# Feed-forward stages that switch from the scaled h to the normed input after two of eleven pairs of weight panels

## The chip, the cores and the metric

One core of a Trainium2 chip runs the whole program. The metric is the device time of one execution in microseconds (us); lower is better. Several timed runs of a kernel are taken and their median is the time of the kernel.

## What is computed

The reference is a chain of two blocks on 256 tokens of width 1024, both two layers deep, in float32. The change touches the four feed-forward stages (FFNs) of the second block, two in each layer:

```
def rmsnorm(x, gain):
    xf = x.astype(jnp.float32)
    y = xf * lax.rsqrt(jnp.mean(xf * xf, axis=-1, keepdims=True) + NORM_EPS_2)
    return (y * gain.astype(jnp.float32)).astype(x.dtype)

def modulate(h, shift, scale):
    return h * (1.0 + scale) + shift

def swiglu(u, wg, wu, wd):
    return (jax.nn.silu(u @ wg) * (u @ wu)) @ wd
...
    for l in range(DEPTH):
        mod = (cond @ ada_w[l] + ada_b[l]).reshape(B, 3 * N_SUB, D_MODEL)[:, None]
        u = modulate(rmsnorm(h, norm_ffn1[l]), mod[:, :, 0], mod[:, :, 1])
        h = h + 0.5 * (1.0 + mod[:, :, 2]) * swiglu(u, ffn1_wg[l], ffn1_wu[l], ffn1_wd[l])
        u = modulate(rmsnorm(h, norm_mix[l]), mod[:, :, 3], mod[:, :, 4])
        ...
        h = h + (1.0 + mod[:, :, 5]) * mixed
        u = modulate(rmsnorm(h, norm_ffn2[l]), mod[:, :, 6], mod[:, :, 7])
        h = h + 0.5 * (1.0 + mod[:, :, 8]) * swiglu(u, ffn2_wg[l], ffn2_wu[l], ffn2_wd[l])
```

The hidden width is 2816. wg and wu are 1024 x 2816, wd is 2816 x 1024.

## The kernel before

**Layout.** Activations lie transposed: 128 channels on the partitions, 256 tokens in the free dimension, so a vector of width 1024 is 8 chunks. Every float32 product is made of three TensorE products in a rounded format: a value is split into a high part (hi, written by ScalarE, ACT) and the rest (lo, written by VectorE, DVE), and hi·hi, hi·lo and lo·hi are summed in PSUM (`parts`, L754 to L759: weights 128x128 stand, the activations move). Each weight panel of 1 MB comes by DMA from the SP queue into one of four raw slots, is cast by ACT into one of three split slots (`scalar_prepare`, L899) and gets its low part from DVE (`vector_prepare`, L905), and only then can TensorE (PE) use it.

**An FFN.** The 22 blocks of 128 hidden channels go in eleven pairs i = 0 to 10. A pair has a panel of wg, a panel of wu (each 256 columns wide: two halves j of 8 chunks of 3 matmuls, 48 matmuls) and, one pair later, a panel of wd that adds to four accumulators (also 48 matmuls). The order on PE is wg0, wu0, wg1, wu1, wd0, wg2, wu2, wd1, wg3 and so on.

**The scaled h.** An FFN does not wait for its norm. `scalar_raw` and `vector_raw` split h times (1 + scale) times the gain, which is the normed input but for one factor per token and the shift. The factor belongs to a column of the product, so it can be applied after it; the shift is appended as two more columns. Each matmul of wg and wu therefore moves 258 columns (tile `u_shift`). After the product, DVE multiplies the bank by the factors (`vector_pair`, L2350 for wg and L2356 for wu, 2 x 258 elements), ACT takes the Silu of the two halves with column 256 as its bias (L2117), DVE adds the bias to the wu half and multiplies (L2361, two instructions), ACT makes the high part of the hidden values (L912, tile `y`) and DVE the low part (L916). The factors are known while wu0 is on PE.

**The order.** All engines run one list of steps (class `Order`) in that order, each engine taking of each step what is its own, and each engine works its queue strictly in order: a wait in front holds up all that stands behind it. `use` of a panel puts the preparation of the panel two places later into the list ahead of the panel's own step. `modulate` steps are DVE dot products (L885) of the matrices behind mod; they come after a wg and a wu step, one each. Of the normed input, tile `u`, the mixers between the FFNs already make use (`vector_modulated`, L2375 and L2381, `scalar_modulated`, L2138): DVE scales h by coefficient and factor into a work tile, ACT adds the shift and writes the high part, DVE the low part.

Of the kernel before, what the change touches and what calls it, by code (L numbers as in the profile page):

```python
# [18 lines left out]
F32 = mybir.dt.float32  # L19
# [42 lines left out]
PAIRS = FC // 2  # L62
PLACES = HIDDEN_BLOCKS // 2
# [5 lines left out]
U_ROW = 384  # L69
# [102 lines left out]
class Order:  # L172
# [259 lines left out]
    def feed_forward(self, n, l, at):  # L432
# [207 lines left out]
class Program:  # L640
# [1254 lines left out]
    def tensor_pair(self, key, j):  # L1895

        pe, u, (hi, lo, _, _) = self.pe, self.b["u_shift"], self.panel(key)
        name, l, i = key
        tag = ("ffn" + name[-1], l)
        if j == 0:  # L1900
# [16 lines left out]
        if j == 1 and not alternate:  # L1917
            last.then_inc(*self.filled.inc(("bank", key, 0), ("read", key)))
# [25 lines left out]
    def scalar_second(self):  # L1944
        act, b = self.act, self.b
        for what, *at in self.steps:
# [9 lines left out]
            elif what == "shifts":  # L1956
                name, l, shift = at
                if before := self.tag_before(name, l):
                    act.wait_ge(self.filled, ("read", ("wu" + before[0][-1], before[1], PAIRS - 1)))
                act.wait_ge(self.dve_wrote, ("coefficients", name, l))  # L1960
                self.scalar_hi(b["u_shift"][:, :, 0, T:T + 2], self.shifts(l, shift), ("shifts", (name, l)))
            elif what == "raw":
                self.scalar_raw(*at)
            elif what == "factors":
# [111 lines left out]
    def scalar_raw(self, before, name, l, at):  # L2076

        act, b, u, order = self.act, self.b, self.b["u_shift"], self.chunk_order(name)
        if name == "ffn2":
            act.wait_ge(self.dve_wrote, ("y_r_out", l, RH - 1))  # L2080
        for i, c in enumerate(order):
            if before:
                act.wait_ge(self.dve_wrote, ("h2", before, c))
            if read := self.u_read(name, l, c):
                act.wait_ge(self.filled, read)
            act.wait_ge(self.dve_wrote, ("coefficients", name, l))
            act.do.activation(u[:, c, 0, 0:T], self.h[:, c, :], ACT.Copy, scale=b["coef"][:, 0, c:c + 1]).then_inc(
# [12 lines left out]
    def scalar_factors(self, name, l):  # L2100
# [3 lines left out]
        if before := self.tag_before(name, l):  # L2104
            act.wait_ge(self.dve_wrote, ("up_scaled", before, PAIRS - 1))
# [4 lines left out]
    def scalar_pair(self, key):  # L2110
        act, (name, l, i) = self.act, key
        tag, at = ("ffn" + name[-1], l), 2 * (i % PLACES)
        buf = self.hidden.tile((tag, i))
        if name.startswith("wg"):
# [4 lines left out]
        else:  # L2119
# [3 lines left out]
            self.scalar_hi(self.b["y"][:, at:at + 2, 0, :], buf[:, :, 0:T], ("hidden", tag, i))  # L2123

# [30 lines left out]
    def vector_second(self):  # L2155
        dve, b = self.dve, self.b
        for what, *at in self.steps:
# [11 lines left out]
            elif what == "shifts":  # L2169
                name, l, shift = at  # L2170
                u = b["u_shift"]
# [3 lines left out]
            elif what == "raw":  # L2175
                self.vector_raw(*at)
            elif what == "first_gate":
# [148 lines left out]
    def vector_raw(self, before, name, l, at):  # L2326

        dve, u, order = self.dve, self.b["u_shift"], self.chunk_order(name)
# [10 lines left out]
    def vector_pair(self, key):  # L2339

        dve, (name, l, i), up = self.dve, key, self.b["up"]
        tag, at = ("ffn" + name[-1], l), 2 * (i % PLACES)
        factors = self.heads(self.b["factors"][:, :], 1).to_broadcast([P, 2, T + 2])
        bank = self.pairs.tile(key)[:, :, 0:T + 2]
        if name.startswith("wg"):
            buf = self.hidden.take((tag, i))
# [13 lines left out]
        for j in range(2):  # L2360
            dve.do.scalar_tensor_tensor(buf[:, j, 0:T], up[:, j, 0:T], up[:, j, T:T + 1], buf[:, j, 0:T], ALU.add,  # L2361
                                        ALU.mult).then_inc(*self.dve_wrote.inc(*[("up", tag, i)] * j))
        self.vector_lo(self.b["y"][:, at:at + 2, 1, :], buf[:, :, 0:T], self.b["y"][:, at:at + 2, 0, :],
# [231 lines left out]
```

## Time and profile before

| | us |
|---|---|
| median of 3 runs | 1976.25 (1976.01 to 1979.4) |
| the profiled execution | 1979.45 |
| its span in the trace | 1978.1 |
| PE busy | 1879.3 (95%) |
| DVE busy | 1352.3 (68%) |
| ACT busy | 955.4 (48%) |

The profile is of one execution. Its span runs from the first to the last instruction; the 1.35 us between 1978.1 and 1979.45 lie around it. All times of rows are counted from the start of the span. A matmul is listed with its whole passage, about 0.28 us, though the next one starts some 0.12 us later; the rate of PE is read from starts. PEclk is the share of full speed at which TensorE's clock was granted. An FFN can be found by its DVE row of L2197: they stand at 805.49, 1204.50, 1395.99 and 1795.19 us.

### The profile page before, as it was taken

The numbers are of one execution on the slowest core, as the hardware profiler recorded it, in microseconds if no ns is written. First come the engines' busy times: TensorE is split into PE (matmuls) and PEld (weight loads), VectorE is DVE, ScalarE is ACT, GpSimd is POOL, SyncE is SP. The second block draws the span as 40 slices with busy tenths as digits, with TensorE's granted clock in tenths as the row PEclk, the third lists the DMA queues.
The fourth block names the chain that finished last, engine by engine and source line by source line (L and its number), as shares of the span: only waits on it lengthen the run. The fifth ranks groups of instructions, "written<-read, shape, count | busy, mean of one in ns | idle before, by whom it ended". The sixth has DMA issues, their size and how long they took to land.

```text
span 1978.1 us, 34269 instructions
## 1 busy us (share of the span) xinstructions
PE 1879.3 (95%) x15080; PEld 1811.9 (92%) x15080; DVE 1352.3 (68%) x1831; ACT 955.4 (48%) x1320; POOL 62.3 (3%) x76
## 2 busy tenths in 40 slices
PE   7998988899999888999999999999999999999998
PEld 7987988899788887999989899999999999799998
DVE  5666676665766767777676857777777776856555
ACT  5564554455645545444455335345434456344443
POOL 0000100000001000000000000001000000010000
PEclk9998999989989998999999999999999999999999
DMA  7453446463443554566545344665666456345551
GB/s 305 173 198 130 185 184 226 184 240 144 186 179 139 222 212 179 226 246 243 218 184 236 117 168 181 248 253 236 235 239 248 193 195 237 125 149 192 177 186 65
DMA packets 59285, 389.71 MB, mean 197 GB/s; under 512 B 6656, under 2 KB 9472, under 8 KB 15232
## 3 DMA queue, kind: packets, MB, share of 16 engines
q1 hardware_dynamic: 59136, 387.52, 51.1%
q8 instruction: 118, 1.93, 0.4%
q14 instruction: 31, 0.25, 0.0%
HBM read 386.45 MB, written 1.05 MB: 196 GB/s over the span
## 4 chain that ended last, share of the span: by engine, by line
PE 67%; DVE 21%; ACT 10%; issue 1%; DMA 0%; POOL 0%; SPq 0%; DVEq 0%; ACTq 0%
PE banks L757 17%; PE banks L758 16%; PE banks L759 16%; DVE weights_split L905 7%; ACT weights_split L899 4%; PE bank L758 4%; PE bank L757 4%; PE bank L759 4%; ACT map L1340 2%; DVE weights L885 1%; DVE xbc L2311 1%; DVE map_stat L1528 1%; ACT map L1346 1%; PE bank L825 1%; PE bank L838 1%
## 5 line engine op out<-in xcount | busy, mean ns | idle before, releaser
L905 DVE TENSOR_TENSOR weights_split<-weights,weights_split 128x2048 fp32r<-128x2048 f32 (+2 forms) x306 | 657.1, 2149 | 320.1 <-ACT weights_split L899 319.4
L757 PE MATMUL banks<-u,weights_split 128*128 128x258 f32 (+2 forms) x2032 | 583.3, 287 | 20.2 <-DVE weights_split L905 11.4
L899 ACT CAST weights_split<-weights 128x2048 fp32r<-128x2048 f32 (+2 forms) x306 | 542.9, 1776 | 77.0 <-PE bank L759 45.2
L758 PE MATMUL banks<-u,weights_split 128*128 128x258 f32 (+2 forms) x2032 | 577.8, 284 | 0.0
L759 PE MATMUL banks<-u,weights_split 128*128 128x258 f32 (+2 forms) x2032 | 577.7, 284 | 0.0
L757 PEld LDWEIGHTS banks<-u,weights_split 128*128 128x128 f32 (+1 forms) x2032 | 389.3, 192 | 24.7 <-DVE weights_split L905 12.4
L758 PEld LDWEIGHTS banks<-u,weights_split 128*128 128x128 f32 (+1 forms) x2032 | 389.2, 192 | 0.4
L759 PEld LDWEIGHTS banks<-u,weights_split 128*128 128x128 f32 (+1 forms) x2032 | 388.7, 191 | 0.4
L757 PE MATMUL banks<-x,weights_split 128*128 128x256 f32 x1056 | 302.4, 286 | 15.0 <-DVE weights_split L905 10.0
L758 PE MATMUL banks<-x,weights_split 128*128 128x256 f32 x1056 | 296.7, 281 | 0.0
L759 PE MATMUL banks<-x,weights_split 128*128 128x256 f32 x1056 | 296.6, 281 | 0.0
L757 PEld LDWEIGHTS banks<-x,weights_split 128*128 128x128 f32 x1056 | 201.4, 191 | 22.7 <-DVE weights_split L905 11.5
L885 DVE CUSTOM_DVE_ANT_0 weights<-weights,cond,small_parameters 128x1024 f32<-128x1024 f32 x160 | 204.4, 1278 | 0.9 <-DMA weights<-in_ada 0.8
L759 PEld LDWEIGHTS banks<-x,weights_split 128*128 128x128 f32 x1056 | 200.9, 190 | 0.0
L758 PEld LDWEIGHTS banks<-x,weights_split 128*128 128x128 f32 x1056 | 200.5, 190 | 0.3
L757 PE MATMUL bank<-y,weights_split 128*128 128x256 f32 x720 | 199.3, 277 | 0.0
L759 PE MATMUL bank<-y,weights_split 128*128 128x256 f32 x720 | 198.9, 276 | 0.0
L758 PE MATMUL bank<-y,weights_split 128*128 128x256 f32 x720 | 198.9, 276 | 0.0
L757 PE MATMUL banks<-y,weights_split 128*128 128x256 f32 (+1 forms) x448 | 133.5, 298 | 4.2 <-ACT b_k L925 4.2
L757 PEld LDWEIGHTS bank<-y,weights_split 128*128 128x128 f32 x720 | 135.3, 188 | 0.0
L758 PEld LDWEIGHTS bank<-y,weights_split 128*128 128x128 f32 x720 | 135.3, 188 | 0.0
L759 PEld LDWEIGHTS bank<-y,weights_split 128*128 128x128 f32 x720 | 135.2, 188 | 0.0
(320 smaller groups left out, 2519.6 us busy)
## 6 DMA issues: line engine op xcount, KB each, us to landing
weights<-in_weights SPq DMA_DIRECT2D x262, 1024.0 KB, 6.9
weights<-in_ada SPq DMA_DIRECT2D x80, 1024.0 KB, 4.8
weights<-in_weights SPq DMA_DIRECT2D x36, 512.0 KB, 5.4
weights<-in_weights SPq DMA_DIRECT2D x4, 576.0 KB, 5.3
constants_second<-in_constants_second SPq DMA_DIRECT2D x1, 1792.0 KB, 9.3
weights<-in_weights SPq DMA_DIRECT2D x2, 640.0 KB, 7.4
h<-in_x SPq DMA_DIRECT2D x2, 512.0 KB, 5.2
out<-xbc SPq DMA_DIRECT2D x4, 256.0 KB, 2.1
```

The costliest lines, as they stand in the source:

```text
L757: pe.matmul(out, left[0], right[0], start=start, stop=False, **more)
L758: pe.matmul(out, left[0], right[1], start=False, stop=False, **more)
L759: return pe.matmul(out, left[1], right[0], start=False, stop=stop, **more)
L825: last = pe.do.matmul(sums[:, col:col + 1], square, self.k("ones")[:, 0:1], start=k == 0 and col == 0, stop=k == chunks - 1 and col == gro ...
L838: last = pe.do.matmul(bank[:, at:at + P], inverse[:, i:i + 1].to_broadcast([P, P]), self.k("ident"), start=True, stop=True)
L885: dve.do.tensor_tensor_reduce(rows, rows, self.cond[:, :], 1.0, bias, ALU.mult, ALU.add, self.mods[:, col:col + 1]).then_inc(*self.dve_wro ...
L899: act.do.copy(split[:, 0, 0:n], raw[:, 0:n]).then_inc(*self.act_wrote.inc(("weights", key)))
L905: dve.do.tensor_tensor(split[:, 1, 0:n], raw[:, 0:n], split[:, 0, 0:n].bitcast(F32), ALU.subtract).then_inc(*self.dve_wrote.inc(("weights" ...
L1340: act.do.activation(probs[:, lo:hi], probs[:, lo:hi], ACT.Exp, bias=st[:, i:i + 1], accum_out=st[:, 2 + i:3 + i]).then_inc(*self.act_wrote ...
L1346: act.do.activation(probs[:, lo:hi], probs[:, lo:hi], ACT.Copy, scale=st[:, 4 + i:5 + i]).then_inc(*self.act_wrote.inc(*[("normalised" if ...
L1528: dve.do.tensor_reduce(st[:, i:i + 1], probs[:, lo:hi], AX.X, ALU.max, negate=True).then_inc(*self.dve_wrote.inc(("maxima", name)))
L2311: dve.do.scalar_tensor_tensor(dst[:, c, :], src[:, c, i:i + T], tap(i), dst[:, c, :], ALU.mult, ALU.add).then_inc(*self.dve_wrote.inc(*[(" ...
```

## The change

Only pairs 0 and 1 (RAWS = 2) multiply the scaled h, which moves to a tile of its own, `raw`. Meanwhile the normed input is made into `u`, in four steps `normed` put between the steps of pair 1: scaled chunks 0 to 2, then 3 to 5 with the low parts of 0 to 2, then 6 and 7 with the low parts of 3 to 5, then the low parts of 6 and 7. From pair 2 on PE multiplies `u`, 256 columns; ACT takes one Silu over both halves straight from PSUM, and DVE makes one product of the wu bank and it.

```diff
+RAWS = 2
...
@@ feed_forward
-            if i < PAIRS:
+            if i < RAWS:
+                self.normed(n, l, at, 3 * i - 3)
+                self.pair("wg" + n, l, i)
+                self.normed(n, l, at, 3 * i)
+                self.pair("wu" + n, l, i)
+                self.normed(n, l, at, 3 * i + 3)
+            elif i < PAIRS:
                 self.pair("wg" + n, l, i)
                 self.pair("wu" + n, l, i)
...
-            self.run(self.accumulate("wd" + n, l, i - 1))
+            down = self.accumulate("wd" + n, l, i - 1)
+            next(down)
+            if i < RAWS:
+                self.normed(n, l, at, 3 * i + 6)
+            self.run(down)
+
+    def normed(self, n, l, at, first):
+
+        self.add("normed", "ffn" + n, l, at, range(first, min(first + 3, DC)), range(max(first - 3, 0), min(first, DC)))
...
@@ second_tiles
-        u = sb("u", [P, DC, 2, U_ROW], F32R)
-        b["u_shift"], b["u"] = u[:, :, :, 0:T + 2], u[:, :, :, 0:T]
+        b["u"] = sb("u", [P, DC, 2, T], F32R)
+        b["raw"] = sb("raw", [P, DC, 2, T + 2], F32R)
...
+    def tensor_normed_pair(self, key, j):
...
+            pe.wait_ge(self.dve_wrote, ("weights", key))
+        order, cols = self.chunk_order(tag[0]), slice(j * P, (j + 1) * P)
+        for c in order:
+            pe.wait_ge(self.dve_wrote, ("u", tag, c))
+            last = self.parts(self.pairs.tile(key)[:, j, 0:T], (hi[:, c, cols], lo[:, c, cols]),
+                              (u[:, c, 0, :], u[:, c, 1, :]), c == order[0], c == order[-1])
...
@@ scalar_pair
+        if name.startswith("wg") and i >= RAWS:
+            act.wait_ge(self.filled, ("bank", key, 0))
+            act.wait_ge(*self.hidden.free((tag, i)))
+            act.do.activation(buf[:, :, 0:T], self.pairs.tile(key)[:, :, 0:T], ACT.Silu).then_inc(
+                *self.act_wrote.inc(("bank", key, 0)))
...
+    def scalar_normed(self, name, l, at, scale, low):
...
+            act.wait_ge(self.dve_wrote, ("scaled_u", (name, l), c))
+            act.do.activation(b["u"][:, c, 0, :], b["squares"][:, c, :], ACT.Identity,
+                              bias=self.mods[:, 72 * l + at + c:72 * l + at + c + 1]).then_inc(
+                *self.act_wrote.inc(("hi", ("u", (name, l), c))))
...
+    def vector_normed(self, name, l, at, scale, low):
...
+            dve.do.scalar_tensor_tensor(b["squares"][:, c, :], self.h[:, c, :], b["coef"][:, 0, c:c + 1],
+                                        b["factors"][:, 0:T], ALU.mult, ALU.mult).then_inc(
+                *self.dve_wrote.inc(("scaled_u", tag, c)))
+        for c in order[low.start:low.stop]:
+            dve.wait_ge(self.act_wrote, ("hi", ("u", tag, c)))
+            dve.do.scalar_tensor_tensor(b["u"][:, c, 1, :], b["squares"][:, c, :],
+                                        self.mods[:, 72 * l + at + c:72 * l + at + c + 1],
+                                        b["u"][:, c, 0, :].bitcast(F32), ALU.add, ALU.subtract).then_inc(
+                *self.dve_wrote.inc(("u", tag, c)))
...
+    def vector_normed_pair(self, key):
...
+        dve.do.tensor_tensor(buf[:, :, 0:T], self.pairs.tile(key)[:, :, 0:T], buf[:, :, 0:T], ALU.mult).then_inc(
+            *self.dve_wrote.inc(("up", tag, i)))
```

The waits on the last use of the scaled h (in `shifts`, `raw` and `factors`) name pair RAWS - 1 in place of the last pair.

## Rows read from the trace of the kernel before

**Rows 1.** The page's first part: busy us, share of the span, instructions.

```profile
PE 1879.3 (95%) x15080; PEld 1811.9 (92%) x15080; DVE 1352.3 (68%) x1831; ACT 955.4 (48%) x1320; POOL 62.3 (3%) x76
```

**Rows 2.** Stretches (first, last FFN): us; busy PE, PEld, DVE, ACT, POOL; PEclk; DMA share; GB/s.

```profile
817.80:965.80 148.00, 148.00 (x1250) 148.00 (x1250) 106.58 (x104) 61.95 (x53) 0.00 (x0) 1.00 0.64 256
1802.00:1955.40 153.40, 153.40 (x1298) 153.40 (x1297) 90.52 (x73) 63.34 (x55) 0.00 (x0) 1.00 0.46 168
```

**Rows 3.** Timeline of PE: first matmuls of wd0, of wg2 and of wd1.

```profile
812.39 0.28 PE L757 MATMUL bank<-y,weights_split 128*128 128x256 f32 x1
817.84 0.28 PE L757 MATMUL banks<-u,weights_split 128*128 128x258 f32 x1
829.44 0.28 PE L757 MATMUL bank<-y,weights_split 128*128 128x256 f32 x1
```

**Rows 4.** Timeline of PE in the mixers: two unbroken runs, 168 and 72 matmuls.

```profile
1024.99 0.28 PE L757 MATMUL banks<-u,weights_split 128*128 128x256 f32 x1
1044.79 0.28 PE L757 MATMUL banks<-weights_split,u 128*128 128x256 f32 x1
1657.52 0.28 PE L757 MATMUL banks<-u,weights_split 128*128 128x256 f32 x1
1665.68 0.28 PE L757 MATMUL banks<-u,weights_split 128*128 128x256 f32 x1
```

**Rows 5.** Timeline of DVE around pair 1 of the first FFN.

```profile
805.49 0.17 DVE L2197 TENSOR_SCALAR coef<-modulations 128x8 f32<-128x8 f32 x1
806.69 2.29 DVE L905 TENSOR_TENSOR weights_split<-weights,weights_split 128x2048 fp32r<-128x2048 f32 x1 [1.03 <-ACT weights_split L899]
808.90 0.69 DVE L2350 TENSOR_TENSOR hidden<-banks,factors 128x516 f32<-128x516 f32 x1
809.50 1.27 DVE L885 CUSTOM_DVE_ANT_0 weights<-weights,cond,small_parameters 128x1024 f32<-128x1024 f32 x1
812.35 2.29 DVE L905 TENSOR_TENSOR weights_split<-weights,weights_split 128x2048 fp32r<-128x2048 f32 x1 [1.57 <-ACT weights_split L899]
814.56 0.69 DVE L2356 TENSOR_TENSOR xbc<-banks,factors 128x516 f32<-128x516 f32 x1
815.28 0.88 DVE L2361 SCALAR_TENSOR_TENSOR hidden<-xbc,hidden 128x256 f32<-128x256 f32 x2
816.85 0.69 DVE L916 TENSOR_TENSOR y<-hidden,y 128x512 fp32r<-128x512 f32 x1 [0.69 <-ACT y L912]
```

**Rows 6.** Timeline of ACT around pair 1 of the first FFN.

```profile
804.76 1.90 ACT L899 CAST weights_split<-weights 128x2048 fp32r<-128x2048 f32 x1
809.62 0.91 ACT L2117 ACTIVATE hidden<-hidden 128x256 f32<-128x256 f32 x2 [2.96 <-DVE hidden L2350]
810.43 1.89 ACT L899 CAST weights_split<-weights 128x2048 fp32r<-128x2048 f32 x1
816.20 0.62 ACT L912 CAST y<-hidden 128x512 fp32r<-128x512 f32 x1 [3.88 <-DVE hidden L2361]
```

**Rows 7.** Groups by line, 970 to 990: the mixers' steps from h to u.

```profile
L2381 DVE SCALAR_TENSOR_TENSOR u<-hidden,modulations,u 128x256 fp32r<-128x256 f32 x8 | 3.8, 480 | 0.4 <-ACT u L2138 0.4
L2375 DVE SCALAR_TENSOR_TENSOR hidden<-h,coef,bank 128x256 f32<-128x256 f32 x8 | 3.7, 476 | 1.2 <-PE bank L838 1.2
L2138 ACT ACTIVATE u<-hidden,modulations 128x256 fp32r<-128x256 f32 x8 | 4.0, 507 | 4.4 <-DVE hidden L2375 4.4
```

**Rows 8.** All of line L885: duration min/median/max in ns, first and last start.

```profile
L885 DVE CUSTOM_DVE_ANT_0 weights<-weights,cond,small_parameters x160: 1262/1277/1417, 29.5 to 1725.4; 128x1024 f32<-128x1024 f32 x160
```

**Rows 9.** Stretches as in rows 2, after idle times of PE.

```profile
783.80:787.20 3.40, 0.87 (x4) 0.87 (x5) 1.77 (x7) 3.11 (x10) 0.29 (x1) 0.50 0.00 0
787.20:790.60 3.40, 3.40 (x18) 3.40 (x18) 3.40 (x5) 3.40 (x10) 2.83 (x5) 0.50 0.00 0
1012.60:1016.00 3.40, 0.44 (x4) 0.15 (x2) 2.48 (x2) 1.36 (x2) 0.00 (x0) 0.98 1.01 429
1016.00:1019.30 3.30, 3.30 (x16) 3.30 (x17) 3.09 (x8) 0.51 (x1) 0.00 (x0) 0.50 0.85 300
```

More of the change, by code:

```diff
@@ L68 @@
 SPLIT_SLOTS = 3
-U_ROW = 384
 AHEAD = 2
@@ L1895, in tensor_pair @@
     def tensor_pair(self, key, j):
-        pe, u, (hi, lo, _, _) = self.pe, self.b["u_shift"], self.panel(key)
+        pe, u, (hi, lo, _, _) = self.pe, self.b["raw"], self.panel(key)
         name, l, i = key
         tag = ("ffn" + name[-1], l)
+        if i >= RAWS:
+            self.tensor_normed_pair(key, j)
+            return
         if j == 0:
@@ L1917, in tensor_pair @@
         if j == 1 and not alternate:
+            last.then_inc(*self.filled.inc(("bank", key, 0), ("read", key)))
+    def tensor_normed_pair(self, key, j):
+        pe, u, (hi, lo, _, _) = self.pe, self.b["u"], self.panel(key)
+        tag = ("ffn" + key[0][-1], key[1])
+        if j == 0:
+            self.pairs.take(key)
+            pe.wait_ge(*self.pairs.free(key))
+            pe.wait_ge(self.dve_wrote, ("weights", key))
[4 more added lines that the diff above has]
+                              (u[:, c, 0, :], u[:, c, 1, :]), c == order[0], c == order[-1])
+        if j == 1:
             last.then_inc(*self.filled.inc(("bank", key, 0), ("read", key)))
@@ L1958, in scalar_second @@
                 if before := self.tag_before(name, l):
-                    act.wait_ge(self.filled, ("read", ("wu" + before[0][-1], before[1], PAIRS - 1)))
+                    act.wait_ge(self.filled, ("read", ("wu" + before[0][-1], before[1], RAWS - 1)))
                 act.wait_ge(self.dve_wrote, ("coefficients", name, l))
-                self.scalar_hi(b["u_shift"][:, :, 0, T:T + 2], self.shifts(l, shift), ("shifts", (name, l)))
+                self.scalar_hi(b["raw"][:, :, 0, T:T + 2], self.shifts(l, shift), ("shifts", (name, l)))
             elif what == "raw":
                 self.scalar_raw(*at)
+            elif what == "normed":
+                self.scalar_normed(*at)
             elif what == "factors":
@@ L2076, in scalar_raw @@
     def scalar_raw(self, before, name, l, at):
-        act, b, u, order = self.act, self.b, self.b["u_shift"], self.chunk_order(name)
+        act, b, raw, order = self.act, self.b, self.b["raw"], self.chunk_order(name)
         if name == "ffn2":
@@ L2083, in scalar_raw @@
                 act.wait_ge(self.dve_wrote, ("h2", before, c))
-            if read := self.u_read(name, l, c):
-                act.wait_ge(self.filled, read)
+            if earlier := self.tag_before(name, l):
+                act.wait_ge(self.filled, ("read", ("wu" + earlier[0][-1], earlier[1], RAWS - 1)))
             act.wait_ge(self.dve_wrote, ("coefficients", name, l))
-            act.do.activation(u[:, c, 0, 0:T], self.h[:, c, :], ACT.Copy, scale=b["coef"][:, 0, c:c + 1]).then_inc(
+            act.do.activation(raw[:, c, 0, 0:T], self.h[:, c, :], ACT.Copy, scale=b["coef"][:, 0, c:c + 1]).then_inc(
                 *self.act_wrote.inc(("hi", ("raw", (name, l), c))))
@@ L2170, in vector_second @@
                 name, l, shift = at
-                u = b["u_shift"]
+                u = b["raw"]
                 dve.wait_ge(self.act_wrote, ("hi", ("shifts", (name, l))))
@@ L2176, in vector_second @@
                 self.vector_raw(*at)
+            elif what == "normed":
+                self.vector_normed(*at)
             elif what == "first_gate":
@@ L2326, in vector_raw @@
     def vector_raw(self, before, name, l, at):
-        dve, u, order = self.dve, self.b["u_shift"], self.chunk_order(name)
+        dve, u, order = self.dve, self.b["raw"], self.chunk_order(name)
         for i in range(DC + 1):
@@ L2345, in vector_pair @@
         if name.startswith("wg"):
-            buf = self.hidden.take((tag, i))
+            buf = self.hidden.tile((tag, i))
             dve.wait_ge(self.filled, ("bank", key, 0))
```

30 lines of the change are left out of this document (28 added, 2 removed).

## The prediction

> **What bounds the kernel now.** I read the page's busy times first, then busy time by stretch, then the timelines around one pair. PE is busy 95% of the span, DVE 68% and ACT 48% [rows 1], and in the FFNs even that says too little: from pair 2 on PE is busy 148.00 of 148.00 us in the first FFN and 153.40 of 153.40 us in the last, at the full clock, while DVE has a quarter to two fifths of its time free and DMA a third or more [rows 2]. So in the FFNs PE's rate is the time. Two things can follow from the change there: each matmul gets shorter, which counts in full, and PE begins to wait, which counts in full as well. Work taken from DVE and ACT counts only where PE waits for it.
>
> **Part 1: 258 columns become 256.** From the first matmul of wd0 to that of wg2 there are 48 starts in 817.84 - 812.39 = 5.45 us, 113.5 ns each (113.3 after the first few); from wg2 to wd1 96 starts in 829.44 - 817.84 = 11.60 us, 120.8 ns each [rows 3]. The former move 256 columns, the latter 258. So two columns seem to cost 7.5 ns, not two columns' share of 258. Nine pairs of four FFNs have 9 x 96 x 4 = 3456 such matmuls: 3456 x 7.5 ns = 25.9 us.
>
> But 256 columns have two rates. In the mixers, in products with the tile `u`, one unbroken run has 168 starts in 1044.79 - 1024.99 = 19.80 us, 117.9 ns each, another 72 in 1665.68 - 1657.52 = 8.16 us, 113.3 ns each [rows 4]. The rate holds through such a run and can differ after a break. If an FFN fell into the slow one, its pairs would gain only 3.0 ns a matmul and its wd panels, 1728 matmuls from wd1 on in all, would lose the 4.5 ns that they now have: 3456 x 3.0 - 1728 x 4.5 = 10.4 - 7.8 = 2.6 us for all four. Both ends are rows of this case; I take 21 us, four fifths of the way to the fast rate, since a run that follows wd0 without a break starts fast, and PE is never let out of the FFN but where it waits (part 2).
>
> The Trainium skill ("TensorE: Matmul & The Clock Gate", section "Back-to-back issue gap") puts the gap of an isolated matmul at its columns divided by 2.4 GHz plus a constant. By that, two columns would be worth an estimated 0.8 ns, 2.9 us in all; the rows differ by 7.5 ns, and I go by them, but the rule stands among the rivals.
>
> **Part 2: making the normed input.** Per FFN DVE gets 8 scalings and 8 low parts and ACT 8 high parts, at 0.476, 0.480 and 0.507 us each by the same steps in the mixers [rows 7]; in a row DVE starts one every 0.40 us (two in 0.88) [rows 5]. That would be 6.4 us of DVE, and over the FFN it is more than paid back. What matters is where it stands: the steps lie in the queues ahead of weight preparation, and each ACT part waits for DVE. I write the queues out for the first FFN, with the durations of rows 5 to 7.
>
> Today wd0's cast starts at 804.76 and its low part at 806.69 [rows 5, 6]. After: DVE ends the gates at 805.66 and scales chunks 0 to 2 until 806.9; ACT waits for these, ends the third high part at 807.4, and only then casts wd0, to 809.25. Low part of wd0 809.3 to 811.55; PE wants it at 812.39, so that still holds, by 0.8 us. DVE then scales the wg1 bank (0.69) to 812.2, does its modulation (1.2) to 813.3, scales chunks 3 to 5 to 814.6 and makes the low parts of 0 to 2, to 815.8. ACT has Silu of wg1 from 812.2 to 813.1 (0.91), high parts 3 to 5 until 815.1, then the cast of wg2 to 816.9, 4.6 us later than the 810.43 of today [rows 6]. Low part of wg2: 816.95 to 819.25 against 812.35 today [rows 5]. PE comes to wg2 at 817.84 [rows 3]: **it waits 1.4 us**.
>
> DVE goes on with wu1: scaling to 819.85, the two products to 820.85, ACT's high part (0.62) to 821.5, low part (0.69) to 822.2, modulation to 823.4. Only now do chunks 6 and 7 get scaled (824.2), then the low parts of 3 to 5 come at 824.65, 825.05, 825.45. ACT casts wu2 behind high parts 6 and 7, 824.7 to 826.6; its low part, which stands ahead of those of chunks 6 and 7 on DVE, takes 826.65 to 828.9; chunks 6 and 7 are ready at 829.3 and 829.7. PE has three matmuls for each chunk, 0.34 us: chunks 0 to 2 from 819.25 to 820.3, **a wait of 4.35 us**, chunks 3 to 5 until 825.8, **a wait of 3.5 us**, the last chunk until 830.1. Without waits half 0 would end at 817.84 + 24 x 0.1133 = 820.56. So wg2 is **9.5 us late**.
>
> Everything before `normed` lies in the same order in the other FFNs. The modulations end at 1725.4 + 1.3 [rows 8], so the last FFN has none: the two at 1.2 us drop out of the chain, wg2's low part ends near 818.5 on the same scale, chunks 3 and 7 come at 822.7 and 827.8, and half 0 ends 7.5 us late. Sum: 3 x 9.5 + 7.5 = **36 us lost**. Since no row shows these steps in this place, I bound it: at the free-running 0.40 us for all parts without any wait of ACT for DVE the chain is about 1.5 us an FFN shorter, with 0.1 us for each of some ten hand-overs 1 us longer: 30 to 40 us.
>
> **Part 3: the clock.** After a stretch in which PE was busy 0.44 of 3.40 us the next had a granted clock of 0.50 (1.2 GHz) and only 16 matmuls started or ran in 3.3 us; after 0.87 busy of 3.40 us the next 3.40 us had 18, at 0.50 as well [rows 9], against 3.40 / 0.1133 = 30 at 2.4 GHz. From 817.84 to 829.7 PE would be busy some 3 of 12 us, so I expect half clock when it resumes: one such stretch costs 1.6 us; part of one to two of them, 1 to 2.5 us an FFN. I take 7 us in all (4 to 10).
>
> **Part 4: from pair 2 on.** DVE loses one product of 0.69 and 0.88 - 0.69 of the second step, ACT waits for no scaling before Silu. None of it is on PE's path today [rows 2], so it brings nothing. The new Silu over 512 columns from PSUM shows in no row; between the 0.62 of a cast of that size and the 0.91 of two halves [rows 6] it lies under the 5.4 us of wu. PE's period falls from 17.05 to about 16.3 us for the same 3 MB of weights; the DMA share of 0.64 [rows 2] becomes 0.67, which fits. Of `raw`, 768 matmuls keep 258 columns at another row pitch: nothing by the rate of today, and with the 4.5 ns between the two rates of rows 4 as the bound either way, 3.5 us. The looser waits in `raw` and `shifts` free nothing: what they wait for then is the last wd panel, with or without them.
>
> **Sum.** Against the profiled execution, 1979.45 us with its span of 1978.1: -21 + 36 + 7 = +22, 2001.5. The median lies 3.2 us under that execution: 1976.25 + 22 = **1998 us**. Its own range: gain 26 to 3, loss 30 to 40, clock 4 to 10; not all ends at once, 1987 to 2012.
>
> **Rivals.** *The normed input is ready in time* (faster). Then PE never waits, there is no low clock, and 21 us are won (26 at most): **1955 us**. It decides at 817.84 for wg2's weights and chunk 0 and at 820.2 for chunk 7. For it: DVE is free for over a quarter of that stretch [rows 2]. Against it: that free time is DVE waiting for ACT's casts (1.57 us before the low part of wg2 [rows 5]), and the change puts more of the same hand-overs in front of these casts; it would have to come 9.5 us earlier than I count. 10%.
>
> *The shorter matmul brings nearly nothing*: PE leaves its waits in the slow rate of 256 columns and keeps it to the end of the FFN, so that the gain is 2.6 us. 1976.25 - 3 + 36 + 7 = **2016 us**. For it: a run of 168 matmuls kept that rate [rows 4]. Against it: wd panels after 258-column panels run at 113.5 [rows 3], and one of the two runs of rows 4 is fast. 12%. The Trainium skill's formula of part 1, with an estimated gain of 2.9 us, would end at the same time; the 7.5 ns of rows 3 speak against it.
>
> *Half the stall*: PE waits for the weights and chunk 3 but chunks 6 and 7 come with them, or a queue runs further ahead than I wrote. 1976.25 - 21 + 18 + 3 = **1976 us**, where gain and loss cancel. 8%, a quarter of it faster, half the same.
>
> **How the numbers follow.** 70% for 1998, 12% for 2016, 8% for 1976, 10% for 1955. The range of 8 in 10 leaves out the fast rival and the far ends: 1978 to 2020. Faster by over 0.2% (4 us, about what a measurement of this kernel can tell from no change): 10 + 2 = 12%. Within 0.2%: 4%. Slower: 84%.
>
> **What would show it.** Part 1: starts of wg3 in the new trace 113.3 ns apart (117.9 in the rival). Part 2: DVE's low part of wg2 near 817 and those of chunks 6 and 7 after wu2's, near 829, on the scale of the first FFN; among PE's waits a new one of some 9 us an FFN at the new line of `u`, in two or three pieces; less in the last FFN. Part 3: PEclk 0.5 just after. I am wrong if PE goes from wd0 into wg2 without a wait, or if PE waits later in the FFN too, which would mean that casts or DMA don't keep up with a period of 16.3 us.

## The result and the profile after

| | before | after |
|---|---|---|
| median, us | 1977.67 (4 runs) | 2000.62 (4 runs) |
| lowest to highest | 1976.01 to 1979.4 | 1996.75 to 2011.97 |
| the profiled execution, its span | 1979.45, 1978.1 | 2011.97, 2010.7 |

The ratio is 1.0125, with an interval of 1.0082 to 1.0169: the change costs 23 us. The profiled execution is the longest of the four of the changed kernel, and that spread, 15 us against 3 before, turns out to belong in part to the result.

In the kernel after, `parts` are L771 to L773, the cast of weights L913, their low part L919, the scaling of chunks L2433, their high part L2176 and their low part L2438. The first part of its page, columns as in [rows 1]:

```profile
PE 1881.9 (94%) x15080; PEld 1811.4 (90%) x15080; DVE 1322.0 (66%) x1787; ACT 958.2 (48%) x1316; POOL 62.6 (3%) x76
```

DVE has 30 us less to do than in [rows 1], and the kernel is slower all the same. PE is no busier than before by more than 2.6 us, in a span that is 32.6 us longer. So PE stands still, and PE's waits (line waited for: us in total, times, longest) say where:

```profile
PE banks L771 <- DVE weights_split L919: 27.1, 14, 8.8
PE banks L771 <- DVE u L2438: 24.4, 8, 3.9
```

Before, the first of these lines read

```profile
PE banks L757 <- DVE weights_split L905: 21.4, 9, 8.8
```

so five waits for weights were added, among them one for wg2 in each of the four FFNs. The second line is new: two waits in each of the four FFNs. The timeline of PE in the first FFN shows the three places; in brackets the idle time ahead of the instruction and what ended it:

```profile
819.30 0.36 PE L771 MATMUL banks<-u,weights_split 128*128 128x256 f32 x1 [1.49 <-DVE weights_split L919]
824.49 0.58 PE L771 MATMUL banks<-u,weights_split 128*128 128x256 f32 x1 [3.90 <-DVE u L2438]
829.15 0.58 PE L771 MATMUL banks<-u,weights_split 128*128 128x256 f32 x1 [2.37 <-DVE u L2438]
```

These are the first matmul of wg2 and those of chunks 3 and 6; wu2 starts at 834.28. Before, wg2 took 5.80 us; here 834.28 - 819.30 = 14.98 us, after a start that is already late. Between the waits there are 9 matmuls and no more, as [rows 3] and the plan of three per chunk say. DVE's timeline shows why the chunks come when they do:

```profile
816.86 2.29 DVE L919 TENSOR_TENSOR weights_split<-weights,weights_split 128x2048 fp32r<-128x2048 f32 x1 [1.20 <-ACT weights_split L913]
...
821.97 1.28 DVE L899 CUSTOM_DVE_ANT_0 weights<-weights,cond,small_parameters 128x1024 f32<-128x1024 f32 x1
...
823.17 0.87 DVE L2433 SCALAR_TENSOR_TENSOR squares<-h,coef,factors 128x256 f32<-128x256 f32 x2
823.96 1.27 DVE L2438 SCALAR_TENSOR_TENSOR u<-squares,modulations,u 128x256 fp32r<-128x256 f32 x3
826.41 2.29 DVE L919 TENSOR_TENSOR weights_split<-weights,weights_split 128x2048 fp32r<-128x2048 f32 x1 [1.18 <-ACT weights_split L913]
828.62 0.88 DVE L2438 SCALAR_TENSOR_TENSOR u<-squares,modulations,u 128x256 fp32r<-128x256 f32 x2
```

The low part of wg2, at 812.35 in [rows 5], starts at 816.86. The low parts of chunks 3 to 5 stand behind a modulation, those of 6 and 7 behind the low part of wu2, which itself waits for ACT. ACT's timeline has the other half of the chain: the cast of wg2, at 810.43 in [rows 6], now stands behind high parts that wait for DVE's scaling:

```profile
813.71 1.31 ACT L2176 ACTIVATE u<-squares,modulations 128x256 fp32r<-128x256 f32 x3 [0.69 <-DVE squares L2433]
814.93 1.90 ACT L913 CAST weights_split<-weights 128x2048 fp32r<-128x2048 f32 x1
...
823.68 0.91 ACT L2176 ACTIVATE u<-squares,modulations 128x256 fp32r<-128x256 f32 x2 [2.36 <-DVE squares L2433]
824.50 3.68 ACT L913 CAST weights_split<-weights 128x2048 fp32r<-128x2048 f32 x2
```

The stretches around the last wait (columns as in [rows 2]) show the clock:

```profile
825.90:829.30 3.40, 1.03 (x6) 0.74 (x4) 2.89 (x3) 2.28 (x2) 0.00 (x0) 0.50 1.01 426
829.30:832.50 3.20, 3.20 (x15) 3.20 (x16) 3.20 (x3) 0.00 (x0) 0.00 (x0) 0.50 0.95 361
832.50:834.30 1.80, 1.80 (x18) 1.80 (x17) 0.40 (x2) 0.00 (x0) 0.00 (x0) 1.00 0.90 282
```

When work came back PE ran 15 matmuls in 3.20 us at 1.2 GHz, as in [rows 9], and then went on at the full clock.

The rest of an FFN has no wait, but not one rate. First matmuls of wu2 and wu3, one period of 144 matmuls apart, in the first and in the last FFN (timeline of PE):

```profile
834.28 0.28 PE L771 MATMUL banks<-u,weights_split 128*128 128x256 f32 x1
...
851.24 0.28 PE L771 MATMUL banks<-u,weights_split 128*128 128x256 f32 x1
...
1851.58 0.28 PE L771 MATMUL banks<-u,weights_split 128*128 128x256 f32 x1
...
1867.90 0.28 PE L771 MATMUL banks<-u,weights_split 128*128 128x256 f32 x1
```

16.96 / 144 = 117.8 ns a matmul in the first FFN, and by the same reading in the second and third; 16.32 / 144 = 113.3 ns in the last. Before, the period was 17.05 us in all. So the panels from wu2 to wd10, 153.06 us before, take 152.64 us in three FFNs and 146.88 in one.

**Where the 32.6 us of the profiled execution are.** From wd0's start to wu2's, against 256-column matmuls at 113.3 ns without a wait: the resumption at chunk 6 is 9.49, 9.47, 9.49 and 7.48 us late in the four FFNs, 35.9 us; what follows until wu2 takes 1.73, 1.56, 2.63 and 1.51 us more than 30 matmuls at 113.3 ns, 7.4 us. The gain is 3 x 0.42 + 6.18 us from wu2 to wd10 and 4 x 0.36 on wg2 itself (5.80 - 5.44), 8.9 us. 35.9 + 7.4 - 8.9 = 34.4; the parts outside the FFNs are 1.8 us shorter in this execution.

### The profile page after: what moved, and what is told of

Read it like the earlier page. It is cut to its first block, busy times and chain, and to the rows that moved or that the text cites. A ratio compares the mean times of both kernels' runs of the same rounds, so it can differ in the third digit from the quotient of the medians.

```text
span 2010.7 us, 34181 instructions
## 1 busy us (share of the span) xinstructions
PE 1881.9 (94%) x15080; PEld 1811.4 (90%) x15080; DVE 1322.0 (66%) x1787; ACT 958.2 (48%) x1316; POOL 62.6 (3%) x76
## 4 chain that ended last, share of the span: by engine, by line
PE 62%; DVE 24%; ACT 12%; issue 1%; DMA 0%; POOL 0%; SPq 0%; DVEq 0%; ACTq 0%
PE banks L771 16%; PE banks L772 15%; PE banks L773 15%; DVE weights_split L919 9%; ACT weights_split L913 6%; PE bank L772 4%; PE bank L771 4%; PE bank L773 4%; DVE weights L899 2%; ACT map L1354 1%; DVE xbc L2368 1%; DVE map_stat L1542 1%; ACT map L1360 1%; PE bank L839 1%; DVE y L930 1%
## 5 line engine op out<-in xcount | busy, mean ns | idle before, releaser
L919 DVE TENSOR_TENSOR weights_split<-weights,weights_split 128x2048 fp32r<-128x2048 f32 (+2 forms) x306 | 657.3, 2148 | 401.7 <-ACT weights_split L913 401.0
L913 ACT CAST weights_split<-weights 128x2048 fp32r<-128x2048 f32 (+2 forms) x306 | 543.0, 1776 | 111.5 <-PE bank L773 84.9
L771 PE MATMUL banks<-u,weights_split 128*128 128x256 f32 x1776 | 509.5, 287 | 41.4 <-DVE u L2438 24.4
L772 PE MATMUL banks<-u,weights_split 128*128 128x256 f32 x1776 | 503.1, 283 | 0.0
L773 PE MATMUL banks<-u,weights_split 128*128 128x256 f32 x1776 | 502.9, 283 | 0.0
L771 PEld LDWEIGHTS banks<-u,weights_split 128*128 128x128 f32 x1776 | 342.0, 193 | 47.6 <-DVE u L2438 26.4
L773 PEld LDWEIGHTS banks<-u,weights_split 128*128 128x128 f32 x1776 | 341.1, 192 | 0.5
L772 PEld LDWEIGHTS banks<-u,weights_split 128*128 128x128 f32 x1776 | 340.3, 192 | 0.4
L771 PE MATMUL banks<-x,weights_split 128*128 128x256 f32 x1056 | 301.9, 286 | 14.4 <-DVE weights_split L919 10.4
L773 PE MATMUL banks<-x,weights_split 128*128 128x256 f32 x1056 | 296.0, 280 | 0.0
L771 PEld LDWEIGHTS banks<-x,weights_split 128*128 128x128 f32 x1056 | 201.6, 191 | 22.1 <-DVE weights_split L919 11.1
L771 PE MATMUL bank<-y,weights_split 128*128 128x256 f32 x720 | 201.7, 280 | 0.0
L773 PE MATMUL bank<-y,weights_split 128*128 128x256 f32 x720 | 201.3, 280 | 0.0
L772 PE MATMUL bank<-y,weights_split 128*128 128x256 f32 x720 | 201.3, 280 | 0.0
L773 PEld LDWEIGHTS banks<-x,weights_split 128*128 128x128 f32 x1056 | 201.2, 191 | 0.0
L771 PE MATMUL banks<-y,weights_split 128*128 128x256 f32 (+1 forms) x448 | 134.2, 299 | 3.1 <-ACT b_k L939 3.1
L771 PEld LDWEIGHTS bank<-y,weights_split 128*128 128x128 f32 x720 | 136.7, 190 | 0.0
L773 PEld LDWEIGHTS bank<-y,weights_split 128*128 128x128 f32 x720 | 135.8, 189 | 0.0
```

The costliest lines, as they stand in the source:

```text
L771: pe.matmul(out, left[0], right[0], start=start, stop=False, **more)
L772: pe.matmul(out, left[0], right[1], start=False, stop=False, **more)
L773: return pe.matmul(out, left[1], right[0], start=False, stop=stop, **more)
L913: act.do.copy(split[:, 0, 0:n], raw[:, 0:n]).then_inc(*self.act_wrote.inc(("weights", key)))
L919: dve.do.tensor_tensor(split[:, 1, 0:n], raw[:, 0:n], split[:, 0, 0:n].bitcast(F32), ALU.subtract).then_inc(*self.dve_wrote.inc(("weights" ...
```

## The experiments

The theory: late chunks and weights cost 36 us, the clock behind them 7, two columns bring 26 us where PE runs at its faster rate. The rivals: two columns bring little; the loss lies elsewhere than in the waits; the slower rate comes from the normed tile itself and not from the break ahead of it. The experiments were timed on several chips; each ratio is to the kernel before, timed beside it.

**after_again: the changed kernel once more,** timed beside the experiments.

> The changed kernel once more. Theory of two rates: a 256-column matmul runs at 113 or 118 ns a start, drawn anew where an FFN resumes after its wait and kept to its end. Then the period of three panels is 16.3 or 17.0 us, each FFN for itself, in another mixture than in the first profile (slow, slow, slow, fast), and the time is 1995 us plus 5.8 us for each slow FFN. Rival: the rate belongs to the code (to the tile's place or the panel), then the mixture is slow, slow, slow, fast again and the time near 2011 us.

2002.99 us (1992.33 to 2010.67), ratio 1.0130 (1.0086 to 1.0174). In its profile the third and the last FFN have the period of 16.32 us and the first two 16.96. The first profile had only the last at 16.32. First matmuls of wu2 and wu3 in the third FFN, in the first profile and in this one:

```profile
1444.16 0.28 PE L771 MATMUL banks<-u,weights_split 128*128 128x256 f32 x1
...
1461.12 0.28 PE L771 MATMUL banks<-u,weights_split 128*128 128x256 f32 x1
```

```profile
1446.01 0.28 PE L771 MATMUL banks<-u,weights_split 128*128 128x256 f32 x1
...
1462.33 0.28 PE L771 MATMUL banks<-u,weights_split 128*128 128x256 f32 x1
```

The rate is not a property of the program alone: it differs between two executions of it, one FFN at a time, and an FFN keeps the one it has. (Whether both ran on one chip is not known.) The profiled execution took 2010.67 us, 4 us over the 1995 + 2 x 5.8 of the expectation: the clock behind the waits cost 9.1 us in it in place of 7.4, and the parts outside the FFNs are 2.7 us longer than in the first profile. One FFN at the slower rate costs 152.64 - 146.88 = 5.76 us.

**columns_alone: the gain without the cost.** The kernel before, with 256 columns from pair 2 on. It leaves the shift out of pairs 2 to 10: Silu and the product after it are still the same instructions, on a column that an earlier pair left.

```diff
+        w = T + 2 if i < 2 else T
-                last = self.parts(self.pairs.tile(key)[:, at, 0:T + 2], ...
-                                  (u[:, c, 0, :], u[:, c, 1, :]), ...
+                last = self.parts(self.pairs.tile(key)[:, at, 0:w], ...
+                                  (u[:, c, 0, 0:w], u[:, c, 1, 0:w]), ...
...
```

(and the same width in `vector_pair`).

> The kernel before with 256 columns instead of 258 from pair 2 on and nothing else in other places: the scaled h and the factors stay, the shift is left out of these pairs (Silu without a bias, no addition in the up product). No wait is added. Theory: 3456 matmuls gain 7.5 ns, 25.9 us, and since PE never stops between wd0 and the end all FFNs run at the fast rate: 1977.7 - 25.9 = 1952 us, period 16.3 us. Rival, two columns are worth 0.8 ns or the slow rate sets in: 2.6 to 3 us, 1975 us.

1951.62 us (1951.02 to 1952.28), ratio 0.9874 (0.9858 to 0.9890), beside 1977.39 for the kernel before: 25.8 us, and 25.8 / 3456 = 7.5 ns for two columns. PE goes from wd0 into wg2 without a break, and its timeline has wg2 and wu2 at

```profile
815.25 0.28 PE L757 MATMUL banks<-u,weights_split 128*128 128x256 f32 x1
...
820.69 0.28 PE L757 MATMUL banks<-u,weights_split 128*128 128x256 f32 x1
```

5.44 us apart, 113.3 ns a matmul, and all four FFNs stay there. The rival that two columns bring little is out.

**made_not_used: the cost without the gain.** The normed input is made as in the changed kernel and nothing multiplies it; all pairs take the scaled h, 258 columns.

```diff
-RAWS = 2
+RAWS = PAIRS
+MAKE = 2
-            if i < RAWS:
+            if i < MAKE:
```

(both conditions in `feed_forward`).

> The normed input is made as in the changed kernel, but no product uses it: all pairs multiply the scaled h with 258 columns. Theory of the queues, with what pair_later showed (wu2's weights are late too): PE waits 1.5 us for wg2's and 3.9 us for wu2's weights in three FFNs, 0.8 and 2.7 in the last, 19.7 us in all, and loses 1 to 2 us an FFN at half clock behind it: 2000 to 2006 us. Rival: the waits come only from products waiting for chunks of the normed input, then 1977 to 1983 us.

2000.28 us (1994.66 to 2002.1), ratio 1.0105 (1.0081 to 1.0128), 23 us over the kernel before. In the first FFN PE waits at wg2 and at wu2 and nowhere else:

```profile
821.47 0.36 PE L772 MATMUL banks<-raw,weights_split 128*128 128x258 f32 x1 [1.49 <-DVE weights_split L920]
831.03 0.55 PE L772 MATMUL banks<-raw,weights_split 128*128 128x258 f32 x1 [3.58 <-DVE weights_split L920]
```

Just having the steps in the queues costs that much, by late weights and the clock behind their waits, for no chunk is waited for here: in the four FFNs wg2 starts 5.4 us late in all, wu2 another 14.1, and the periods behind wu2 are 5.8 us longer than those that follow; together 25.3 us, and the stretches from wd0 to the end of wd10 are 25.2 us longer than in the kernel before.

**pair_later: the chunks get a pair more.** The normed input is made in the same place, but used from pair 3 on.

```diff
-RAWS = 2
+RAWS = 3
+MAKE = 2
-            if i < RAWS:
+            if i < MAKE:
```

> The normed input is made at the same place, but used one pair later: pair 2 still multiplies the scaled h with 258 columns. Theory of the queues (PE waits because ACT's parts of the normed input stand ahead of the weight casts, and because chunks 3 to 7 come late): the wait for the chunks is gone, the wait for the weights of wg2 stays, 1.5 us in three FFNs and 0.8 in the last, 5.4 in all, and 3072 matmuls gain 7.5 ns, 23.0 us: 1977.7 + 5.4 - 23.0 = 1960 us, all four FFNs at 16.3 us a period, because wd1 comes at the fast rate after 258 columns without a break. Rival: the work itself is too much for DVE and ACT wherever it is used, then about 1990 us. Rival on the rates: slow FFNs also here, 1960 to 1983 us.

1988.28 us (1986.06 to 1990.25), ratio 1.0059 (1.0042 to 1.0076): nearly half the loss is still there, and my 1960 was wrong. The waits of PE in the first FFN and the stretch behind them:

```profile
PE banks L772 <- DVE weights_split L920: 5.1, 2, 3.6
```

```profile
824.20:828.00 3.80, 3.79 (x19) 3.80 (x20) 3.80 (x5) 0.31 (x1) 0.00 (x0) 0.55 0.95 364
```

No chunk is waited for. But wu2's weights are late as well: their low part on DVE ends at 824.05 in this kernel, and PE wanted them at 820.4. The steps of chunks 6 and 7 push wu2's cast back on ACT. In the changed kernel the same lateness lies under the wait for chunk 6 and shows in no row of waits. From wg2's start to wu2's it takes 9.57 us in three FFNs and 8.37 in the last, against 5.80; and the first period behind that is longer by 1.9, 1.6, 3.1 and 0.2 us than the ones that follow, the half clock but for 0.1 to 0.3 us each that wu2's 258 columns take.

And two FFNs are slow here too, as the rival on the rates had it. First matmuls of wu3 and wu4 in the second FFN:

```profile
1242.60 0.28 PE L772 MATMUL banks<-u,weights_split 128*128 128x256 f32 x1
...
1259.56 0.28 PE L772 MATMUL banks<-u,weights_split 128*128 128x256 f32 x1
```

The second and the last FFN have periods of 16.96 us, the first and the third 16.32. The profiled execution, 1986.06, lies 26 us over the 1960: wu2's weights are 13.9 us of it, the half clock some 6, the two FFNs at the slower rate some 5.7 each. That makes 31 us, and the parts outside the FFNs are 6.6 us shorter than in the kernel before.

**low_first: one step moved.** The last `normed` step, with the low parts of chunks 6 and 7, goes ahead of the preparation of wu2's weights.

```diff
-            down = self.accumulate("wd" + n, l, i - 1)
-            next(down)
             if i < RAWS:
                 self.normed(n, l, at, 3 * i + 6)
-            self.run(down)
+            self.run(self.accumulate("wd" + n, l, i - 1))
```

> The changed kernel with one step moved: the low parts of chunks 6 and 7 stand ahead of the preparation of wu2 instead of behind it. Theory of the queues: they come at 826 instead of 829.5 on the scale of the first FFN; wu2's weights come 0.8 us later and are waited for by some 0.3 us; each FFN gets 3 us back, 12 us in all, at the same number of slow FFNs: 1983 us with none slow to 2000 us with three. Rival: the chunks wait for something else (ACT's high parts, DVE's load as a whole), then as the changed kernel, 1995 to 2012 us.

1987.85 us (1973.76 to 1994.38), ratio 1.0048 (1.0026 to 1.0070), 15 us under after_again on the same chip. From wg2's start to wu2's it is 11.79, 11.92, 12.17 and 11.29 us in place of 15.75, 14.91, 15.92 and 14.40: 13.8 us, of 17.0 between the two profiled executions, both with two FFNs at the slower rate. So the order of two short DVE steps against one long one was the third wait.

**break_only: a break without a normed input.** columns_alone, with wg2 made to wait for wd1's weights. Like columns_alone it leaves the shift out of pairs 2 to 10.

```diff
+            if name.startswith("wg") and i == 2:
+                pe.wait_ge(self.dve_wrote, ("weights", ("wd" + name[-1], l, 1)))
```

> columns_alone (256 columns from pair 2 on, shift left out of these pairs) with one wait more: PE starts wg2 only when the low part of wd1's weights is done, 5.3 us after wd0. Nothing else differs. Theory of two rates: the break costs its 5.3 us and 1 to 2 us at half clock in each FFN, 27 us in all, and after it an FFN runs at 16.3 or 17.0 us a period by chance: 1951.6 + 27 = 1979 us with none slow, 5.8 more for each slow one, some slow ones in the profile. Rival: the slow rate belongs to the normed input's tile or its steps, then all four run at 16.3 and the time is 1979 us with little spread.

1988.05 us (1986.27 to 2006.2), ratio 1.0072 (1.0042 to 1.0103), 36 us over columns_alone. Its timeline of PE in the first FFN, and the stretches behind the break in the first and in the third:

```profile
816.90 0.28 PE L759 MATMUL bank<-y,weights_split 128*128 128x256 f32 x1
822.48 0.55 PE L757 MATMUL banks<-u,weights_split 128*128 128x256 f32 x1 [5.30 <-DVE weights_split L905]
```

```profile
822.40:825.80 3.40, 3.32 (x15) 3.35 (x16) 0.00 (x0) 0.00 (x0) 0.00 (x0) 0.50 1.00 424
825.80:829.20 3.40, 3.40 (x22) 3.40 (x21) 0.00 (x0) 0.00 (x0) 0.00 (x0) 0.64 1.00 424
...
1414.00:1417.40 3.40, 3.28 (x15) 3.31 (x16) 0.00 (x0) 0.00 (x0) 0.00 (x0) 0.50 1.01 429
```

The break itself is some 5.5 us an FFN; the half clock behind it makes wg2 8.24, 8.01, 7.80 and 7.99 us long where columns_alone has 5.44, 10.3 us in all; and the third FFN runs at 16.96 us a period, the other three at 16.32. 4 x 5.5 + 10.3 + 5.8 = 38 us, near the difference of the two spans, 1986.7 - 1950.2 = 36.5. One break was enough for the slower rate, with the tile of the kernel before: the normed tile is not needed for it.

**made_ahead: the version that the runs point to.** Pairs 0 to 2 take the scaled h. Four chunks at a time are scaled by DVE behind a modulation, where DVE had been idle; ACT makes their high parts behind its cast of the next weights, and the low parts come one step later, so that no queue waits for the other and no weights are put back.

```diff
-RAWS = 2
+RAWS = 3
...
                 self.pair("wg" + n, l, i)
-                self.normed(n, l, at, 3 * i)
-                self.pair("wu" + n, l, i)
-                self.normed(n, l, at, 3 * i + 3)
+                self.normed(n, l, at, "scale", 4 * i - 4)
+                if i > 1:
+                    self.normed(n, l, at, "low", 4 * i - 8)
+                self.use(("wu" + n, l, i))
+                self.normed(n, l, at, "high", 4 * i - 4)
+                if i > 1:
+                    self.normed(n, l, at, "low", 4 * i - 4)
...
-            down = self.accumulate("wd" + n, l, i - 1)
-            next(down)
-            if i < RAWS:
-                self.normed(n, l, at, 3 * i + 6)
-            self.run(down)
+            self.run(self.accumulate("wd" + n, l, i - 1))
...
```

> The normed input is used from pair 3 on, as in pair_later, and made without ACT waiting for DVE ahead of a weight cast: DVE scales four chunks after wg1's modulation, ACT's high parts stand behind the cast of the next wg panel, low parts one step later. Theory of the queues: no weight panel comes late and no chunk is late, PE goes through the FFN without a wait, and 3072 matmuls gain 7.5 ns: 1977.4 - 23.0 = 1954.5 us, no clock loss, period 16.3 us in all four FFNs. Rival: 16 DVE and 8 ACT instructions more per FFN cost PE time wherever they stand: PE waits for wu2, wg3 or wu3, and the time is 1965 to 1985 us.

1961.07 us (1959.08 to 1966.06), ratio 0.9918 (0.9902 to 0.9935): faster than both kernels. All waits of PE from 784 to 980 us, the first FFN with what leads up to it:

```profile
PE banks L773 <- DVE raw L2394: 5.3, 1, 5.3
PE bank L854 <- DVE statistics L881: 1.3, 1, 1.3
```

Both lie ahead of the FFN; inside it PE never waits, and from wg2 to the end of wd10 it doesn't in the other three either. The 16 instructions of DVE and 8 of ACT are the same as in the changed kernel, so the 36 us were their place in the queues, with the pair more that the chunks have, and not their work. The median is 6.6 us over the 1954.5 expected. The profile is of the longest execution, 1966.06, 11.6 us over it, and in it the second FFN of each layer runs at the slower rate, without any break: from wd0 to the end of wd10 these two take 164.10 us each, the other two 158.38, so 11.4 us in all. How many FFNs were slow in the shorter executions was not seen. The first matmuls of wd0 and of wg2 in the first and in the second FFN:

```profile
815.13 0.28 PE L773 MATMUL bank<-y,weights_split 128*128 128x256 f32 x1
...
820.59 0.28 PE L773 MATMUL banks<-raw,weights_split 128*128 128x258 f32 x1
...
1207.81 0.28 PE L773 MATMUL bank<-y,weights_split 128*128 128x256 f32 x1
...
1213.46 0.28 PE L773 MATMUL banks<-raw,weights_split 128*128 128x258 f32 x1
```

5.46 us there, 5.65 here, or 113.7 and 117.7 ns. wd0 multiplies the same tile `y` as before; what differs from the kernel before, where it took 5.45 us in every FFN, is the tile that the 258-column matmuls ahead of it read: `raw` has rows 258 elements apart, `u_shift` had 384. (Where `y` lies differs too: the tile `u` laid out ahead of it is smaller.)

**before_pitch258: the row pitch in the kernel before.** The rows of `u_shift`, and of `u` in the mixers, which is the same memory, lie 258 elements apart; the tiles laid out behind, `y` among them, move up.

```diff
-U_ROW = 384
+U_ROW = 258
```

> The kernel before with one number changed: the rows of its scaled h (and of the normed input in the mixers) lie 258 elements apart instead of 384. Theory of the pitch: the change's new tile raw, whose rows lie 258 apart, is what leaves the second FFN of each layer in the slow rate of 256 columns even where PE never waits. Then the wd panels of both second FFNs start every 117.8 ns and those of both first FFNs every 113.3 ns, and the wg and wu panels run at about 119.5 ns in place of 120.8: 2 x 528 x 4.5 ns = 4.8 us lost, 4224 x 1.4 ns = 5.9 us won, so about 1976 us. Rival: the slow rate comes from the normed steps or from the matmuls on u, then all wd panels stay at 113.3.

1978.93 us (1974.32 to 1983.74) beside 1980.73 for the kernel before, ratio 0.9994 (0.9979 to 1.0008): no difference that can be told, but the trace is another one. wd0 and wg2 in the first and in the second FFN:

```profile
806.65 0.28 PE L757 MATMUL bank<-y,weights_split 128*128 128x256 f32 x1
...
812.31 0.28 PE L757 MATMUL banks<-u,weights_split 128*128 128x258 f32 x1
...
1208.22 0.28 PE L757 MATMUL bank<-y,weights_split 128*128 128x256 f32 x1
...
1213.66 0.28 PE L757 MATMUL banks<-u,weights_split 128*128 128x258 f32 x1
```

5.66 and 5.44 us: one pitch, both rates, by FFN, and the other way round than in made_ahead. 258-column matmuls take 119.4 ns here in place of 120.8, which pays for the slower wd panels.

**made_ahead_264: another pitch.** made_ahead with the rows of `raw` 264 elements apart.

```diff
-        b["raw"] = sb("raw", [P, DC, 2, T + 2], F32R)
+        b["raw"] = sb("raw", [P, DC, 2, 264], F32R)[:, :, :, 0:T + 2]
```

> made_ahead with the rows of raw 264 elements apart instead of 258. Theory of the pitch, if a multiple of 8 elements is enough to behave as 384 does: no FFN in the slow rate, 2 x 5.5 = 11 us less for the profiled run and some 8 us in the median: 1953 us. If not enough: as made_ahead, 1961 us, second FFN of each layer at 17.0 us a period. Rival (the rate depends on the order of the chunks in the second FFNs alone): 1961 us as well, but then before_pitch258 shows no slow wd panels.

1975.31 us (1972.57 to 1978.33), ratio 0.9970 (0.9958 to 0.9981). By the medians that is 14 us more than made_ahead, but on another chip, where the kernel before took 1980.73 us in place of 1977.22; by the ratios it is 10 us, for six more elements of room between rows. `u`, `y` and the weights are laid out ahead of `raw`, so of what PE reads in an FFN only the pitch of `raw` is another. wd0 and wg2 in the first FFN:

```profile
807.95 0.28 PE L773 MATMUL bank<-y,weights_split 128*128 128x256 f32 x1
...
813.61 0.28 PE L773 MATMUL banks<-raw,weights_split 128*128 128x258 f32 x1
```

5.66 us, 117.9 ns, and all four FFNs have periods of 16.96 us. made_ahead with rows 384 apart was not run.

## Why the prediction was right, and where it was not

**The bound** held: in the FFNs PE's rate and PE's waits are the time. DVE's 30 us less brought nothing.

**Part 2, the stall,** held step by step. Wg2 was to start at 819.25, chunk 3 to come at 824.65 and chunk 6 at 829.3; PE took them up at 819.30, 824.49 and 829.15. 9.5, 9.5, 9.5 and 7.5 us became 9.49, 9.47, 9.49 and 7.48. A queue written out by hand from durations of before, in the order of the list, was exact to 0.2 us, hand-overs and all. The last FFN is the shorter one, as said, for want of modulations. What the schedule held but I did not draw from it: wu2's weights, ready at 828.9 in my own working, were late too. It costs nothing here, as the chunks are later still, but it made my 1960 for pair_later wrong. The wait that is named in the trace is only the last of several.

**Part 3, the clock,** 7 us: 7.4 us in the profiled execution, 9.1 in that of after_again, both within its 4 to 10.

**Part 1, the gain,** is right as a price: 7.5 ns and 25.9 us were read, columns_alone measures 25.8. By its formula for an isolated matmul the Trainium skill ("TensorE: Matmul & The Clock Gate", section "Back-to-back issue gap") gives an estimated 0.8 ns for these two columns; the run says 7.5 ns, so the measurement decides. What failed is the value that I took from it, 21 us, by the reason that "a run that follows wd0 without a break starts fast". My own part 2 puts a break of 1.4 us and two longer ones between wd0 and the run, and in the second FFN of each layer wd0 itself is at the slower rate, 5.65 us in place of 5.45. In the profiled execution the gain was 8.9 us: three FFNs at 117.8 ns bring 0.8 us each and one at 113.3 brings 6.5, near what the two bounds of part 1 (2.6 and 25.9 for four) give by FFN. (The lower bound is added up from too few matmuls: wd1 to wd10 are 10 panels, 1920 matmuls and not 1728, so by the same prices it is 10.4 - 8.6 = 1.8 us; the forecast moves by less than 1 us.) The rival of the slow rate was thus no rival of the forecast but a mixture within it, drawn for each FFN, at 5.8 us each: hence a good part of the 15 to 18 us between executions of one kernel. Not all of it: the kernel before spreads by 7 to 13 us where 12 to 20 executions were timed, and the parts outside the FFNs differ by 7 us between the profiles of the experiments. The median, 23 us over before, would need a gain of 20 us if stall and clock are the same 43 us in each execution; that the executions without a profile mostly had one slow FFN is worked out from that and not seen. So stall and clock were foreseen, but that the median came within 3 us of 1998 is in part luck: the 21 us stood on a reason that does not hold, and the profiled execution lies 10 us over the 2001.5 that the sum gives for it.

**Part 4** held. Silu straight from PSUM took 600 ns (group of L2155: busy us, mean ns, idle before), the single product 692, and neither delays PE:

```profile
L2155 ACT ACTIVATE hidden<-banks 128x512 f32<-128x512 f32 x36 | 21.6, 600 | 142.1 <-PE banks L773 142.1
L2452 DVE TENSOR_TENSOR hidden<-banks,hidden 128x512 f32<-128x512 f32 x36 | 24.9, 692 | 30.3 <-PE banks L773 30.3
```

Of `raw`'s row pitch I said nothing by the rate of today, with 3.5 us as a bound. In the changed kernel it moved little, as a stop follows wd0; that it can set the rate of a whole FFN, as made_ahead and made_ahead_264 show, I had not thought of.

**The rivals.** Ready in time (1955): made_ahead is that case, by another order, at 1961. Half the stall (1976): low_first and pair_later take away parts of the stall and end at 1988, since late weights, the clock and the slower rate stay.

## What to carry to other kernels

Work that is free by an engine's share of busy time is not free by its place: write out the queue of each engine in list order, with what each step waits for, before a step is put ahead of another engine's feed, and look also at what is late behind the wait that shows. Put a producer's steps where each engine's next item is ready anyway (scale, cast, then high part, then low part one step later); here that, with the input used one pair later, turned +23 us into -16. Where a stage runs at PE's rate, read that rate from starts, for each stage and in more than one execution, before counting on a shorter matmul.

## What was not expected of the hardware

The same matmul of 256 columns with its weight load starts every 113.3 or every 117.8 ns, at the full granted clock in both. A run without a break keeps its rate for an FFN, 150 us. Two things were seen to go with it. A break with 256-column matmuls behind it: there the rate differs between executions and FFNs (after, after_again, low_first, break_only). And the tile read just ahead: where 258-column matmuls lead without a break into wd0, rows 384 elements apart gave 113.3 ns in every FFN seen (before, columns_alone, break_only), rows 258 apart gave 113.3 in half of them, and rows 264 apart 117.8 in all four. In pair_later and made_not_used 258-column matmuls of `raw` follow the break, and the FFNs behind have the pattern of made_ahead, 113.3 in the first and 117.8 in the second FFN of each layer: there the rate went with the tile, as far as two profiles show, and not from execution to execution. The two FFNs of a layer take the chunks in different orders, the second 4 to 7 first, so the last 258-column matmuls ahead of wd0 read chunk 7 in the one and chunk 3 in the other. It may thus be the address of these rows that counts and not the pitch as such; no run tells the two apart. What decides the rate behind a break, why the pitch or the address does, and why at 258 the first FFN of a layer is slow in before_pitch258 and the second in made_ahead, stay open: no view of the trace shows what differs inside a matmul.
